# The fifth modulation round moved behind the first chunk's norm, and the second output projection moved ahead of the second query, in the prologue of a two-layer hybrid transformer kernel

## The chip, the cores and the metric

The kernel is one program on one core of a Trainium2 chip. The metric is device microseconds per execution. Three runs of the kernel before gave 2354.44, 2357.83 and 2358.13 us; their median is 2357.83 us.

The engines have these names in the profile: PE is the matrix engine (PEld its weight loads), DVE the vector engine, ACT the scalar engine, POOL the general one, which here issues the gathers, and SP the one that issues most weight loads. Each runs its own list of instructions in order; between engines only semaphores order the work.

## The reference

Two layers run over 256 latent tokens and 256 context tokens, width 1024. Each layer has an attention mixer and an expert retrieval (PEER), both behind a norm that a conditioning vector shifts and scales:

```python
for i in range(DEPTH):                       # 2 layers
    mod = jax.nn.silu(c) @ p['ada_w'] + p['ada_b']          # 6 rows of 1024: shift, scale, gate, twice
    mod_c = jax.nn.silu(c_ctx) @ p['ada_w'] + p['ada_b']    # the same for the context
    ...
    y, y_c = mixers[i % N_MIXERS](h, hc, ...)               # attention, ends with @ w_o
    xc = xc + cg_a * y_c
    hc = modulate(rmsnorm(xc, p['norm_ffn']), csh_f, csc_f)
    xc = xc + cg_f * peer_ffn(hc, *p['peer'])
    ...
def peer_ffn(h, w_query, sub_k1, sub_k2, u_tab, v_tab):
    q = (t @ w_query).reshape(nt, PEER_HEADS, 2, PEER_HALF_DIM)
    s1, s2 = q[:, :, 0] . sub_k1, q[:, :, 1] . sub_k2       # 128 scores each
    v1, i1 = lax.top_k(s1, 16); v2, i2 = lax.top_k(s2, 16)
    ...                                                     # best 16 of the 256 sums name 16 experts
    a = gelu(t . u_tab[ec]);  out = (gates * a) . v_tab[ec] # 16 rows of u and v gathered per token and head
```

## The kernel before

The 512 tokens are four chunks of 128, two of context and two of latents. For a chunk and a head, the 16 experts of each token are 16 gathers of 1 MB (a row of u and a row of v for 128 tokens); POOL issues them in one long loop, 768 in all, into places of a ring in `arena`. DVE takes the dot products with u as they land (`dots`, L2244), ACT turns these into weights (L1624, L1631), and PE adds up the v rows (L1369), which frees the place for a later gather.

What matters here is the prologue, before that stream runs. Its parts are these.

*Modulation.* Both layers' modulation is 6 rounds of 8 steps, numbered 0 to 47. Step n is one 1 MB load of weights by SP (`ada(n)` there, L478) and four products on PE (`ada(n)` there, products on L153). After the eight steps of a round DVE takes the sum out of bank 0 (`ada_rows`, L2019 and L2031), and POOL stores it to memory (`store_rows`, L148). Steps 40 to 47 are the sixth round. The places of their weights are few: 40, 43, 45 and 47 share one, 41, 44 and 46 another. So SP starts the load of step 43 only when PE has done step 40, that of 45 when it has done 43, and that of 47 when it has done 45. SP also loads the weights of the second query between 44 and 45.

*First context chunk.* The output projection of chunk 0 (`out_head(0, hd)`, L920) ends with head 7. DVE adds it to the stream (L2147, L2148), ACT squares it, DVE normalises it (`norm_rows`, L2035, L2036). PE turns it (`transposes`, L733), forms the first query (`first_query(0, 0)`, L773) and its scores (`score`, L781). DVE picks the 16 best twice and then the experts (`tops_now`, `choose_first`); the first gather waits for that.

*Second context chunk.* `out_head(1, hd)` projects it, two instructions for each of eight heads. Gathers 1, 2, 3 and 4 go to places that hold the projection's weights: they wait for heads 1, 3, 5 and 7 of it. Gather 5 waits for step 46 and gather 6 for step 47. Before gather 7 POOL stores the sixth round. DVE's order behind the first four dot products is `ada_rows(5)` (needs step 47), adding the second chunk (needs its projection), its norm; PE turns the normed chunk and forms two more queries.

On PE the order is written out by hand: steps 40 to 42, the turning of chunk 0, the first query and score, steps 43 and 44, four heads, the second query, steps 45 and 46, four heads, the second score, step 47, then the expert stream. On ACT `first_queries(1, 0)`, which copies the second query out, stands ahead of the first gates. POOL's list before the first gather ends with the store of the fifth round, the loads of the bias rows for the sixth, and a broadcast of the index row (L664).

Of the kernel before, what the change touches and what calls it, by code (L numbers as in the profile page):

```python
# [20 lines left out]
H = 8  # L21
# [8 lines left out]
LAYERS = 2  # L30
# [10 lines left out]
ADA_ROUNDS = MODW // ADA  # L41
# [41 lines left out]
class Kernel:  # L83
# [187 lines left out]
    def trunk(self):  # L271
# [4 lines left out]
        x, h, hT_at, bank, ident = self.x, self.h, self.hT_at, self.bank, self.ident  # L276
# [194 lines left out]
        with nc.Block() as block:  # L471
# [245 lines left out]
            def _(pe):  # L717
                def ada(n):
                    pe.wait_ge(ada_loaded[ada_place(n)], 16 * ada_turn(n))
                    if n % KD == 0 and n:  # L720
                        pe.wait_ge(bank_taken, n // KD)
                    self.ada_products(bank[0], n % KD, ada_slot(n), self.cs if n < 40 else self.cs_late).then_inc(ada_used, 1)
# [54 lines left out]
                def score(ci, keys):  # L777

                    for side in range(2):
                        at = (2 * side + ci) * NKEY  # L780
                        last = nc.tensor.matmul(S_BANK[:, at:at + NKEY], self.qT[:, side, ci * P:(ci + 1) * P], keys[:, side, :], start=True, stop=True)  # L781
                    return last

                def first_query(e, c, layer=0):

                    if c or e:
                        pe.wait_ge(q_copied, 18 * layer + 2 * c + e + (c and layer))
                    for side in range(2):
                        if c == 0:
                            pe.wait_ge(next_loaded, 48 + 48 * layer) if e else pe.wait_ge(wq_loaded[side], 16 + 240 * layer)  # L790
                        last = queries((next1 if layer else wq_next)[side] if e else self.wq[:, side], side, layer * CTX + c * P, P, e * P)
                    last.then_inc(q_done, 1)
# [122 lines left out]
                def out_head(c, hd, banks):  # L915

                    pe.wait_ge(o_copied, hd + 1)
                    pe.wait_ge(w_o_loaded[hd // 4], 32)
                    for n in range(2):
                        last = nc.tensor.matmul(banks[n][:], hT_at(hd, c * P, P), self.w_o_first[:, hd, n * 512:(n + 1) * 512], start=(hd == 0), stop=(hd == H - 1))  # L920
                        if c == 0 and hd == H - 1:
                            last.then_inc(y_done, 1)
                    if c and hd % 2:
                        last.then_inc(y_done, 1)
# [15 lines left out]
                        ada(n)  # L940

                out_head(0, H - 1, (bank[4], bank[7]))
                pe.wait_ge(silu_done, 2)
                for n in range(40, 43):
                    ada(n)
                pe.wait_ge(hf_ready, 1)
                transposes(0, h, (bank[6], bank[7]), ft_done)
                pe.wait_ge(ft_copied, 2)
# [1 line left out]
                pe.wait_ge(keys_loaded, 16)  # L950
                pe.wait_ge(q_copied, 1)
                score(0, self.keys).then_inc(sc_done, 1)
                for n in range(43, 45):
                    ada(n)
                for hd in range(4):
                    out_head(1, hd, (bank[6], bank[7]))
                first_query(1, 0)
                for n in range(45, 47):
                    ada(n)
                for hd in range(4, H):  # L960
                    out_head(1, hd, (bank[6], bank[7]))
                pe.wait_ge(q_copied, 2)
                pe.wait_ge(tops_done, 1)
                score(1, keys_next).then_inc(sc_done, 1)
# [460 lines left out]
            def _(act):  # L1425
# [30 lines left out]
                def first_rows(kd, stage):  # L1456

                    cs = slice(CC * kd, CC * kd + CC)
                    if stage == 0:
                        act.wait_ge((x_ctx_loaded, x_lat_loaded)[kd], 16)  # L1460
                        for c in range(CC * kd, CC * kd + CC):
                            squares(c, sq_done)
                    if stage == 1:
                        act.wait_ge(mean_done, kd + 1)
                        nc.scalar.activation(std[:, cs], var[:, cs], ACT.Sqrt).then_inc(sqrt_done, 1)
                    if stage == 2:
                        act.wait_ge(rstd0_done, kd + 1)
                        for c in range(CC * kd, CC * kd + CC):
                            nc.scalar.mul(h[:, c * D:(c + 1) * D], x[:, c, :], rstd[:, c:c + 1]).then_inc(h_ready, 1)
# [66 lines left out]
                def first_queries(e, c, layer=0):  # L1536
                    act.wait_ge(q_done, 32 * layer + 2 * c + e + 1 + 2 * (c and layer))
                    if c and layer:
                        act.wait_ge(sc_done, 20)
                    elif c:  # L1540
                        act.wait_ge(sc_done, e + 1)
                    elif layer:
                        act.wait_ge(sc_done, 17)
                    nc.scalar.copy(self.qT[:, :, e * P:(e + 1) * P], Q_BANK[:].rearrange("p (s n) -> p s n", s=2)[:, :, e * P:(e + 1) * P]).then_inc(q_copied, 1)
# [96 lines left out]
                act.wait_ge(rows_done, LAYERS * ADA_ROUNDS - 1)  # L1641
                first_queries(0, 0)
                first_rows(1, 1)
                first_queries(1, 0)
                gates(0)
                first_rows(1, 2)
                act.wait_ge(stored, 16 * NQ * (LAYERS * ADA_ROUNDS - 1))
                gated_identities(0, 0)
                group(0, 0)
# [354 lines left out]
            def _(dve):  # L2004
# [8 lines left out]
                def ada_rows(r):  # L2013

                    at = rows_of(r)
                    dve.wait_ge(rows_loaded[r % 2], 16 * NQ * (r // 2 + 1))
                    dve.wait_ge(ada_used, KD * (r + 1))
                    layer, i = ROUNDS[r]
                    ins = nc.vector.tensor_tensor(at, at, bank[0][:], ALU.add)  # L2019
                    if i == 1:  # L2020
                        ins.then_inc(bank_taken, 1)
                        dve.wait_ge(bank_taken, r + 1)
                        dve.sem_inc(rows_done, 1)
                        return
                    ins.then_inc(bank_taken, 1)
                    dve.wait_ge(bank_taken, r + 1)
                    dve.wait_ge(gains_loaded, 16 * NQ * (layer + 1))
                    first = ((SC_A, None, SC_F)[i] * D - i * ADA) // 512 * Q
                    part = at[first:first + 2 * Q]
                    gain = gains[(2 * Q if i == 0 else 0):(4 * Q if i == 0 else 2 * Q)]  # L2030
                    nc.vector.scalar_tensor_tensor(out=part, in0=part, scalar=1.0, in1=gain, op0=ALU.add, op1=ALU.mult).then_inc(rows_done, 1)  # L2031
# [95 lines left out]
                for u in range(H + 2):  # L2127
# [10 lines left out]
                        rotate(qk_ctx[(u + 1) % 2][1], bank[1], u + 1)  # L2138
                    if u >= 2:
                        ctx_out(u - 2)  # L2140
                ada_rows(LAYERS * ADA_ROUNDS - 2)

                def add_half(c, n, b, gate_row, done, value):

# [106 lines left out]
                add_mix(0, (bank[4], bank[7]), self.mix_rows[:, 0], y_done, (1, 2))  # L2251
                ffn_rstd(0)
                norm_rows(0, self.mix_rows[:, 1], self.gate_f, hf_ready)
                first_mean(1)
                dve.wait_ge(sc_done, 1)
                for side in range(2):
# [420 lines left out]
```

## Time and profile before

| what | value |
|---|---|
| runs | 2354.44, 2357.83, 2358.13 us |
| span of the profiled execution (the page gives no other time of it) | 2354.6 us |
| PE busy | 1642.6 us, 70% |
| DVE busy | 1551.2 us, 66% |
| POOL, ACT busy | 947.4 and 857.3 us, 40% and 36% |
| mean DMA rate | 393 GB/s |
| chain that ended last | DMA 45%, PE 27%, DVE 15% |

The profile is one execution. A share of busy time is a mean over stages that differ: through most of the span the gathers keep the DMA engines full, while in the first 350 us they do not. Times in rows are counted from the start of the span. A matmul of fp32 shows in the trace as two PE records, so one step of modulation is 8 records and one head of the projection 4.

### The profile page before, as it was taken

The numbers are of one execution on the slowest core, as the hardware profiler recorded it, in microseconds if no ns is written. First come the engines' busy times: TensorE is split into PE (matmuls) and PEld (weight loads), VectorE is DVE, ScalarE is ACT, GpSimd is POOL, SyncE is SP. The second block draws the span as 40 slices with busy tenths as digits, with TensorE's granted clock in tenths as the row PEclk, the third lists the DMA queues.
The fourth block names the chain that finished last, engine by engine and source line by source line (L and its number), as shares of the span: only waits on it lengthen the run. The fifth ranks groups of instructions, "written<-read, shape, count | busy, mean of one in ns | idle before, by whom it ended". The sixth has DMA issues, their size and how long they took to land.

```text
span 2354.6 us, 27362 instructions
## 1 busy us (share of the span) xinstructions
PE 1642.6 (70%) x9173; PEld 719.8 (31%) x9173; DVE 1551.2 (66%) x3640; ACT 857.3 (36%) x2552; POOL 947.4 (40%) x840
## 2 busy tenths in 40 slices
PE   7997887768777666868555655679787755555566
PEld 3644543323333222323111111125454311111111
DVE  1226676887766667877767665545767877766654
ACT  2223444436443333444423523233433333332322
POOL 1112343544454444544444444420243645444441
PEclk9998998988988788888787877689998887778768
DMA  9997899999999999999999999983699999999996
GB/s 399 377 371 293 336 397 419 421 421 411 421 421 419 420 419 420 419 420 420 420 418 408 420 422 421 421 342 134 241 388 412 420 421 421 421 422 421 421 421 289
DMA packets 140202, 925.82 MB, mean 393 GB/s; under 512 B 17031, under 2 KB 23975, under 8 KB 33310
## 3 DMA queue, kind: packets, MB, share of 16 engines
q0 software_dynamic: 112816, 807.16, 83.1%
q1 hardware_dynamic: 27102, 116.91, 12.4%
q8 instruction: 72, 1.18, 0.2%
q14 instruction: 68, 0.56, 0.1%
q10 hardware_dynamic: 144, 0.01, 0.0%
HBM read 922.87 MB, written 1.15 MB: 392 GB/s over the span
## 4 chain that ended last, share of the span: by engine, by line
DMA 45%; PE 27%; DVE 15%; issue 5%; ACT 4%; POOL 3%; SPq 0%; POOLq 0%; DVEq 0%; ACTq 0%
DMA arena<-in_uv,small 43%; PE bank L1369 11%; DVE arena L2244 8%; PE bank L773 3%; POOL arena L712 3%; PE bank L738 2%; ACT aux L1631 2%; PE bank L153 1%; PE bank L1160 1%; PE bank L920 1%; PE bank L1097 1%; PE bank L759 1%; DMA arena<-in_ada 1%; DVE aux L2166 1%; PE bank L750 1%
## 5 line engine op out<-in xcount | busy, mean ns | idle before, releaser
L712 POOL DMA_INDIRECT arena<-in_uv,small x764 | 900.9, 1179 | 1202.6 <-PE bank L1369 875.7
L1369 PE MATMUL bank<-arena,aux 64*64 64x512 f32 x5888 | 930.3, 780 | 637.7 <-ACT aux L1631 602.1
L2244 DVE CUSTOM_DVE_ANT_0 arena<-arena,h 128x1024 f32<-128x1024 f32 x764 | 920.9, 1226 | 481.2 <-DMA arena<-in_uv,small 458.6
L1369 PEld LDWEIGHTS bank<-arena,aux 64*64 64x64 f32 x5888 | 264.8, 174 | 1248.2 <-ACT aux L1631 713.5
L1624 ACT ACTIVATE small<-small 128x4 f32<-128x4 f32 (+2 forms) x208 | 43.0, 207 | 1144.7 <-DVE small L2244 1136.6
L1631 ACT ACTIVATE aux<-aux,small 128x64 f32<-128x64 f32 x768 | 207.3, 339 | 7.0 <-ACT small L1624 0.3
L1606 ACT ACTIVATE aux<-small 128x64 f32<-128x64 f32 x768 | 205.7, 339 | 11.3 <-issue 2.6
L773 PE MATMUL bank<-hT,aux 128*128 128x256 f32 (+1 forms) x752 | 163.9, 374 | 5.3 <-DMA aux<-in_w_query 2.5
L773 PEld LDWEIGHTS bank<-hT,aux 128*128 128x128 f32 x752 | 133.9, 196 | 49.4 <-issue 27.8
L1578 ACT ACT_TABLE_LOAD x67 | 86.0, 1283 | 1.2
L2244 DVE DVE_READ_ACCUMULATOR2_ANT small<- 128x1 f32 x768 | 63.4, 83 | 0.0
L148 POOL DMA_DIRECT2D mod_rows<-aux x24 | 12.4, 523 | 120.8 <-DVE aux L2031 71.0
L1595 ACT ACT_TABLE_LOAD x47 | 60.3, 1283 | 0.8
L153 PE MATMUL bank<-arena,aux 128*32 128x512 f32 x288 | 40.5, 675 | 15.1 <-DMA arena<-in_ada 8.4
L2164 DVE MAX8 aux<-bank 128x8 f32<-128x128 f32 x84 | 25.0, 298 | 35.5 <-PE bank L781 25.7
L738 PE MATMUL bank<-arena,hT 128*128 128x384 f32 x128 | 45.4, 515 | 4.1 <-ACT hT L1475 3.0
L759 PE MATMUL bank<-arena 128*128 128x256 f32 x192 | 44.8, 383 | 0.9 <-ACT h L1712 0.9
L759 PEld LDWEIGHTS bank<-arena 128*128 128x128 f32 x192 | 35.8, 190 | 11.7 <-issue 4.5
L2108 DVE TENSOR_TENSOR aux<-bank,aux 128x256 f32<-128x256 f32 x16 | 6.8, 425 | 48.3 <-ACT aux L1499 39.9
L2193 DVE TENSOR_TENSOR aux<-small 128x512 f32<-128x512 uint32 x46 | 31.8, 691 | 2.9
L2195 DVE TENSOR_TENSOR aux<-aux,small 128x512 f32<-128x512 f32 x46 | 31.8, 692 | 1.6
L738 PEld LDWEIGHTS bank<-arena,hT 128*128 128x128 f32 x128 | 25.6, 202 | 23.4 <-ACT hT L1475 4.2
(278 smaller groups left out, 1626.3 us busy)
## 6 DMA issues: line engine op xcount, KB each, us to landing
arena<-in_ada SPq DMA_DIRECT2D x36, 1024.0 KB, 9.9
aux<-in_w_query SPq DMA_DIRECT2D x43, 512.0 KB, 9.3
arena<-in_uv,small POOLq DMA_INDIRECT x764
arena<-in_w_head SPq DMA_DIRECT2D x16, 512.0 KB, 10.3
hT<-in_ada SPq DMA_DIRECT2D x7, 1024.0 KB, 8.5
arena<-in_w_qkv SPq DMA_DIRECT2D x3, 2048.0 KB, 8.5
h<-in_ada SPq DMA_DIRECT2D x5, 1024.0 KB, 12.9
arena<-in_w_o SPq DMA_DIRECT2D x4, 1024.0 KB, 10.0
```

The source lines that it names most:

```text
L153: last = self.nc.tensor.matmul(bank[s * Q:(s + 1) * Q, :], cs[:, k, :], weights[:, 2 * s:2 * s + 2, :], start=(k == 0), stop=(k == KD - 1))
L712: nc.gpsimd.indirect_dma_start(out=slot_at(pos), out_offset=None, in_=d["uv"][unit // FIRST], in_offset=bass.IndirectOffsetOnAxis(ap=self. ...
L738: last = nc.tensor.matmul(b[:, 0:HALF], hT_at(k, c * P, P), self.w_in[half][:, k, :], start=(k == 0), stop=(k == KD - 1))
L759: last = nc.tensor.matmul(b[:, half * 256:half * 256 + 256], wq_head[:, k, half * P:half * P + P], cT[:, k, at:at + 256], start=(k == 0), ...
L773: last = nc.tensor.matmul(Q_BANK[:, side * 256 + at:side * 256 + at + width], weights[:, k, :], hT_at(k, lo, width), start=(k == 0), stop= ...
L1369: last = nc.tensor.matmul(bank[2 * r + m][out:out + 64, :], self.dg[rr, (s + o) % 8, :], slot_at(at)[rr, cols], start=first, stop=False)
L1578: nc.scalar.activation(self.warm, self.iota[:, 0:1], ACT.Gelu).then_inc(warmed, 1)
L1595: nc.scalar.activation(self.gate[:, m % 4, :], self.top, ACT.Exp, bias=self.nb, accum_out=self.es).then_inc(gate_done, 1)
L1606: last = nc.scalar.mul(self.gid[:, k, :], self.ident2, self.gate[:, m % 4, g * GRP + k:g * GRP + k + 1])
L1624: nc.scalar.activation(self.w[:, n % 2, ks], self.a[:, n % 2, ks], ACT.Gelu).then_inc(gelu_done, 1)
L1631: nc.scalar.mul(self.dg[:, s % 8, :], self.gid[:, k % GRP, :], self.w[:, n % 2, k:k + 1]).then_inc(diag_ready, 1)
L2244: last = nc.vector.tensor_tensor_reduce(out=slot_at(at)[:, 0:D], in0=slot_at(at)[:, 0:D], in1=h[:, c * D:(c + 1) * D], scale=1.0, scalar=0 ...
```

## The change

PE: steps 40 to 42 go from before the norm of chunk 0 to behind the first score. Six heads of the second projection follow, then steps 43 and 44, the last two heads, steps 45 and 46, and only then the second query. DVE: `ada_rows` of the fifth round goes from before the first chunk's addition to behind its norm. ACT: `first_queries(1, 0)` goes behind the gates and the scaling of the latent chunks.

```diff
@@ PE
                 out_head(0, H - 1, (bank[4], bank[7]))
-                pe.wait_ge(silu_done, 2)
-                for n in range(40, 43):
-                    ada(n)
                 pe.wait_ge(hf_ready, 1)
                 transposes(0, h, (bank[6], bank[7]), ft_done)
...
                 score(0, self.keys).then_inc(sc_done, 1)
+                pe.wait_ge(silu_done, 2)
+                for n in range(40, 43):
+                    ada(n)
+                for hd in range(6):
+                    out_head(1, hd, (bank[6], bank[7]))
                 for n in range(43, 45):
                     ada(n)
-                for hd in range(4):
+                for hd in range(6, H):
                     out_head(1, hd, (bank[6], bank[7]))
-                first_query(1, 0)
                 for n in range(45, 47):
                     ada(n)
-                for hd in range(4, H):
-                    out_head(1, hd, (bank[6], bank[7]))
+                first_query(1, 0)
                 pe.wait_ge(q_copied, 2)
@@ ACT
                 first_rows(1, 1)
-                first_queries(1, 0)
                 gates(0)
                 first_rows(1, 2)
+                first_queries(1, 0)
                 act.wait_ge(stored, 16 * NQ * (LAYERS * ADA_ROUNDS - 1))
                 gated_identities(0, 0)
@@ DVE
-                ada_rows(LAYERS * ADA_ROUNDS - 2)
...
                 norm_rows(0, self.mix_rows[:, 1], self.gate_f, hf_ready)
+                ada_rows(LAYERS * ADA_ROUNDS - 2)
                 first_mean(1)
```

On PE, from the first score (L781 at the top) to the second (L781 at the end): L153 is a step of modulation (four rows a step), L920 the second projection (two a head), L773 the second query.

```order
 L781 MATMUL bank<-aux 128x128 x2
 L153 MATMUL bank<-arena,aux 32x512 x8
-L920 MATMUL bank<-arena,hT 128x512 x8
+L153 MATMUL bank<-hT,aux 32x512 x4
+L920 MATMUL bank<-arena,hT 128x512 x12
+L153 MATMUL bank<-arena,aux 32x512 x8
+L920 MATMUL bank<-arena,hT 128x512 x4
+L153 MATMUL bank<-arena,aux 32x512 x8
 L773 MATMUL bank<-hT,aux 128x128 x16
-L153 MATMUL bank<-arena,aux 32x512 x8
-L920 MATMUL bank<-arena,hT 128x512 x8
 L781 MATMUL bank<-aux 128x128 x2
```

Steps 40 to 42 now head this stretch, so the first L153 of 8 rows is steps 40 and 41 instead of 43 and 44; the projection is whole before steps 45 and 46, and the query is last.

On DVE, behind the last copy of the context attention (L2124): the addition of chunk 0 (L2146, L2147, numbered one lower than before), its norm (L2158 to L2036), and the fifth round's rows (L2019, L2031).

```order
 L2124 COPY hT<-bank 128x256 x2
+L2146 TENSOR_TENSOR bank<-bank,arena 128x512
+L2147 TENSOR_TENSOR x<-x,bank 128x512
+L2146 TENSOR_TENSOR bank<-bank,arena 128x512
+L2147 TENSOR_TENSOR x<-x,bank 128x512
+L2158 TENSOR_SCALAR small<-small 128x1
+L2160 RECIPROCAL small<-small 128x1
+L2035 SCALAR_TENSOR_TENSOR h<-x,small,arena 128x1024
+L2036 TENSOR_TENSOR h<-h,arena 128x1024
 L2019 TENSOR_TENSOR aux<-aux,bank 128x512
 L2031 SCALAR_TENSOR_TENSOR aux<-aux 64x512
```

The two rows of the fifth round stood ahead of these eight and now stand behind them. SP's and POOL's lists are unchanged.

## Rows read from the trace of the kernel before

**Rows 1.** The page: the span, and GB/s in 40 slices of the span.

```profile
span 2354.6 us, 27362 instructions
...
GB/s 399 377 371 293 336 397 419 421 421 411 421 421 419 420 419 420 419 420 420 420 418 408 420 422 421 421 342 134 241 388 412 420 421 421 421 422 421 421 421 289
```

**Rows 2.** Chain of waits, 190 to 270 us: start, duration, what.

```profile
190.36 3.57 PE bank L773 x32
...
195.78 3.65 PE bank L920 x8
...
200.22 8.34 DMA arena<-in_uv,small
...
209.82 0.61 DVE aux L2019
...
217.76 1.23 DVE h L2036
...
220.85 3.85 PE bank L773 x32
...
263.99 5.16 PE bank L738 x16
```

**Rows 3.** Timeline, 160 to 194 us: start, duration, engine, line, operation.

```profile
162.19 1.98 PE L920 MATMUL bank<-arena,hT 128*128 128x512 f32 x4
...
163.73 0.68 DVE L2147 TENSOR_TENSOR bank<-bank,arena 128x512 f32<-128x512 f32 x1
...
169.36 1.94 PE L153 MATMUL bank<-hT,aux 128*32 128x512 f32 x8 [1.43 <-DMA hT<-in_ada]
...
173.87 6.28 PE L773 MATMUL bank<-hT,aux 128*128 128x128 f32 x32 [0.68 <-ACT hT L1437]
...
181.37 1.92 PE L153 MATMUL bank<-arena,aux 128*32 128x512 f32 x16
...
183.22 7.13 PE L920 MATMUL bank<-arena,hT 128*128 128x512 f32 x16
...
188.76 0.17 DVE L2225 SCALAR_TENSOR_TENSOR small<-small 128x8 int32<-128x8 f32 x1
...
190.20 3.73 PE L773 MATMUL bank<-hT 128*128 128x128 f32 x32
```

**Rows 4.** Timeline of PE, 203 to 237 us.

```profile
204.27 1.06 PE L153 MATMUL bank<-arena,aux 128*32 128x512 f32 x8 [0.98 <-DMA arena<-in_ada]
...
210.83 6.49 PE L1369 MATMUL bank<-arena,aux 64*64 64x512 f32 x32 [5.50 <-ACT aux L1631]
...
219.03 1.09 PE L733 MATMUL bank<-ident,h 128*128 128x128 f32 x8 [1.72 <-DVE h L2036]
...
233.03 3.66 PE L1369 MATMUL bank<-arena,aux 64*64 64x512 f32 x32 [1.54 <-ACT aux L1631]
```

**Rows 5.** Timeline of POOL, 160 to 192 us.

```profile
164.33 2.06 POOL L148 DMA_DIRECT2D mod_rows<-aux  x4 [27.38 <-DVE aux L2031]
171.19 2.06 POOL L137 DMA_DIRECT2D aux<-in_ada_b  x4 [4.80 <-DMA mod_rows<-aux]
181.25 0.29 POOL L664 PARTITION_BROADCAST small<-small  x1 [8.01 <-issue]
190.01 1.19 POOL L712 DMA_INDIRECT arena<-in_uv,small  x1 [8.47 <-issue]
```

**Rows 6.** SP's load of step 45, issued 182.5: time to landing.

```profile
DMA to landing us min/median/max: 4.8/4.8/4.8
```

**Rows 7.** SP's load of step 47, issued 195.0: time to landing.

```profile
L478 SPq DMA_DIRECT2D arena<-in_ada x1: 327/327/327, 195.0 to 195.0; - x1
...
DMA to landing us min/median/max: 9.2/9.2/9.2
```

**Rows 8.** Windows: stretch, busy of PE, PEld, DVE, ACT, POOL, clock, DMA, GB/s.

```profile
206.00:208.00 2.00, 0.00 (x0) 0.00 (x0) 0.00 (x0) 0.00 (x0) 1.06 (x2) 0.58 0.93 262
...
216.00:218.00 2.00, 1.32 (x12) 0.25 (x4) 1.69 (x3) 1.69 (x3) 1.70 (x2) 0.86 0.54 98
```

## The prediction

> **What bounds the kernel now.** I read four views, from wide to narrow. The page's rate by slices shows some 420 GB/s in most slices from the seventh on, and less before, with 293, 336 and 397 GB/s in the fourth to sixth, 177 to 353 us [rows 1]. In the full slices the gathers set the pace, so a delay of the prologue ends up in the total unless the ragged slices absorb it. The chain of waits then shows what the prologue hangs on: PE's list up to the second projection (the second query 3.57 us and the last heads 3.65 us stand in it), then gather 3 at 200.22, which had waited for head 5 and lands after 8.34 us, then DVE's rows of the sixth round at 209.82, the second norm, ending at 218.99, and the next query at 220.85 [rows 2]. So in front of the stream two things meet on DVE at 209.8: the dot products of gathers 0 to 3, and step 47, which PE ended at 205.33 [rows 4]. The gather is late by 4.4 us, the step is early by as much. The timeline and the single loads give the durations below.
>
> **The change part by part.** Nothing is added; everything is the same work in another place.
>
> *Fifth round behind the norm (DVE).* The addition of chunk 0 began at 163.73, directly behind the round's rows; its projection, 162.19 to 164.17, has its first half ready near 163.1 [rows 3]. The gain is between nothing and 0.6 us; I take 0.5. The norm ends near 170.5.
>
> *Steps 40 to 42 behind the first score (PE).* Before the norm they filled a gap and cost at most a few tenths: step 42 ended at 171.30, when the normed chunk was just there. Now PE is idle from 164.2 to 170.7. The first query was slow already, 6.28 us against 3.73 for the same 32 records later [rows 3]; it can become 3.73 at the full clock or 7.46 at the half one. I keep 6.28. The products behind the first score began at 181.37 [rows 3]; now it is 180.9, 0.5 earlier.
>
> *POOL.* The round's rows now come at 171.9 instead of 163.8. Behind them on POOL stand the store (2.06), its wait (4.80), the bias loads (2.06), 8.01 until the broadcast runs and 0.29 for it: 17.2 us from the store's start to the broadcast's end, 164.33 to 181.54 [rows 5]. From 172.4 this ends at 189.6. The indices come at 188.4 (188.93 before, less 0.5), and a gather starts 1.1 behind them [rows 3, 5]. So the first gather is at 190.0 to 190.7: nothing to 0.7 late, and gathers 1 and 2 with it, where they are no longer the last wait.
>
> *Second projection ahead (PE).* A step is 0.96 us at the full clock (1.92 for two), a head 1.78 (7.13 for four) [rows 3]. From 180.9: three steps to 183.8, six heads to 194.5, steps 43 and 44 to 196.4, two heads to 200.0. Head 5 ends at 194.5 instead of 199.5: gather 3 can start near 195.3, 4.9 us earlier, and with 8.34 us its data are there at 203.6, the four dot products at 204.8.
>
> *What is late instead: steps 45 to 47.* Steps 40, 43, 45 and 47 take turns in one place. Step 40 is now done at 181.9, so the load of 43 starts about when that of 45 did before (182.5), and the chain behind the first score is one load longer. The load of 43 meets what that of 45 met, lands in some 5 us [rows 6] and hides behind the heads. Step 43 is done at 195.4 and the load of 45 starts at 195.5. With the gathers in flight that costs what the load issued at 195.0 cost, 9.2 us; alone it would cost 4.8 [rows 6, 7]. With one gather more ahead of it, 1 MB at 421 GB/s, it is 11.7. I take 9.2: 204.7, with 200.3 and 207.2 as ends. PE, out of work since 200.0, waits 4.7 us. Step 46's weights come 2.5 to 5 us later, near 208.
>
> An idle stretch like this halves the clock, from 2.4 to 1.2 GHz: PE stopped at 205.33, the clock was at half within the window of 206 to 208, and the next group took 6.49 us against 3.66 for the same 32 records; full speed came back in the window of 216 to 218 [rows 4, 8]. So I count steps 45 and 46 at 1.94 each [rows 3], to 206.6 and 209.9, and the second query at 5.0, between 3.73 and 6.28, to 214.9. Copy and score take 1.2, as from 180.15 to 181.37 before: 216.1. The load of 47 starts at 206.7 and lands by 215.9, no later; the step ends at 217.1 and DVE has the sixth round's rows at 217.2. Before it was at 209.8 [rows 2]: 7.4 us late. POOL's store of this round, and gather 7 behind it, go with it.
>
> The low end: loads at 4.8, full clock: steps 45 and 46 to 203.8, query 207.5, score 208.7, step 47 at 209.7, rows at 209.8, so not late at all. The high end: 207.2, 211.7, query 7.46 to 219.1, score 220.3, step at 1.94 to 222.2: 12.5 late.
>
> The Trainium skill, "DMA: Bandwidth & Descriptors", section "Queues, rings and completion order", says that a DMA engine takes turns between queues packet by packet. By that rule the load of 45 would run beside the gathers at half of 421 GB/s, 5.0 us, plus the 2.3 that the lone load needs beyond its 2.5 of data: an estimate of 7.3 instead of 9.2, and a total near 8 instead of 10. The row for the load at 195.0 speaks against an even share [rows 7].
>
> *Behind it.* DVE's addition and norm take the same 9.2 us (209.8 to 218.99), and all of it moves: the second chunk is turned at 226.4 instead of 219.03. PE has only the first group in between, 3.66 us to some 221, and idles about as long as it did at 205, so the two queries behind it begin at the half clock: 6.28 for one of them instead of 3.85 [rows 2, 3, 4], 2.4 us more; between nothing and 3.7. Before, the half clock fell on a group that nothing waited for.
>
> **The sum.** 7.4 and 2.4 are 9.8 us later at the third query, with ends of 0 and 16.2. From there the chain stays with PE's list, up to the latents' first projection at 263.99 [rows 2] and beyond, so I carry the delay whole. The profiled execution, 2354.6 us, would be 2364.4. The runs' median is 3.2 us above that span, and the same 9.8 on it gives 2368.
>
> **The rivals.**
>
> *Faster: the gathers decide.* Dot products done at 204.8 instead of 209.8 would move DVE, the norm and the stream by 5.0 us: 2353. It holds only if step 47 is done by 204.8. For: gather 3 is in the chain now. Against: loads of 45 and 47 follow one another from 195.5; even at 4.8 each and two steps of 0.96 that is 207.0, and between them stand query and score. Two landings of under 4 us would be needed.
>
> *No change: the ragged slices absorb it.* At 336 and 397 GB/s the slices from 235 to 353 us leave 12 and 3 us of the DMA unused against 421 [rows 1], more than the delay. If what sets the end there is bytes and not PE, the stream catches up, and 0 to 4 us remain: 2360. For: the chain is mostly DMA later. Against: gathers there are released by PE's groups, which the delay shifts.
>
> *POOL decides.* The 8.47 us ahead of the first gather could hold a load of code of its own, up to 7.5 of them [rows 5], hidden so far by the wait for indices. Then the first gather goes to some 198, gather 3 to 201.8, landing 210.1, dot products 211.4: 1.6 late, and 2.4 for the clock, 2362. Steps 45 to 47 then meet an empty DMA.
>
> **How the numbers follow.** My forecast 0.68, with its own range 2362 to 2374; absorbed 0.16; POOL 0.08; faster 0.08. A measurement here tells some 0.2%, 4.7 us, from no change. Slower by more: 0.66 of the forecast and half of POOL's, 0.70. Within: 0.02, 0.16 and the other half, 0.22. Faster: 0.08. The range goes from 2357, which leaves out the faster case and the lower part of the absorbed one, to 2375, near the high end.
>
> **What would show it.** Right: PE idle 4 to 6 us before the products of step 45, released by the load, at half clock behind it; gather 3 near 195; the DVE row of the sixth round released by PE's step 47 and not by dot products, near 217; the next query near 229, slower than 3.85. Wrong: step 45 without a wait, the sixth round's row at or before 210, the first gather later than 191, or the same delay at 230 us gone by 350.

## The result and the profile after

| | before | changed |
|---|---|---|
| median of five runs each | 2354.44 us | 2368.13 us |
| all runs | 2351.59 to 2358.13 | 2367.86 to 2372.32 |
| span of the profiled execution | 2354.6 us | 2366.3 us |

The ratio is 1.0060 with an interval of 1.0049 to 1.0072: the changed kernel is slower by 13.7 us, between 11.5 and 17.0. The forecast was 2368 us, 9.8 us over the kernel before. (Two further runs of the kernel before lowered its median from 2357.83 to 2354.44, so the forecast time was met although the forecast difference was too small.)

The page of the changed kernel: the span, and GB/s in 40 slices, as [rows 1].

```profile
span 2366.3 us, 27362 instructions
...
GB/s 399 379 313 306 297 399 419 421 420 413 421 421 413 421 419 420 419 420 420 421 419 415 421 421 421 421 340 157 225 377 418 419 421 422 421 422 421 421 421 288
```

The third slice fell from 371 to 313 GB/s and the fifth from 336 to 297, while the fourth rose from 293 to 306: in all, the prologue leaves more of the DMA unused. Counted against 421 GB/s, the third to sixth slices left some 40 us of it unused before and 52 after, an estimate from these rates; the difference is as large as that of the spans. From the seventh to the 26th slice no rate differs by more than 7 GB/s.

The chain of waits of the changed kernel, 183 to 282 us, beside [rows 2]: start, duration, what.

```profile
183.08 10.50 PE bank L920 x24
...
195.50 13.98 DMA arena<-in_ada
...
211.46 5.58 PE bank L773 x32
...
219.34 0.70 DVE aux L2019
...
227.35 1.24 DVE h L2036
...
231.13 6.00 PE bank L773 x32
...
276.36 5.16 PE bank L738 x16
```

Where gather 3 stood (200.22, 8.34 us) there now stands the load of step 46, 13.98 us long. Behind it the steps follow one on another, and the third query, which took 3.85 us, takes 6.00. The latents' first projection comes at 276.36 instead of 263.99: 12.4 us late.

The timeline of PE and DVE in the changed kernel, beside [rows 3] and [rows 4]; in brackets the idle time before and what ended it.

```profile
163.07 0.70 DVE L2146 TENSOR_TENSOR bank<-bank,arena 128x512 f32<-128x512 f32 x1 [4.27 <-PE bank L920]
...
173.09 5.99 PE L773 MATMUL bank<-hT,aux 128*128 128x128 f32 x32 [0.68 <-ACT hT L1437]
...
204.56 1.93 PE L153 MATMUL bank<-arena,aux 128*32 128x512 f32 x8 [5.49 <-DMA arena<-in_ada]
...
207.74 1.23 DVE L2243 CUSTOM_DVE_ANT_0 arena<-arena,h 128x1024 f32<-128x1024 f32 x1 [3.75 <-DMA arena<-in_uv,small]
...
209.52 1.94 PE L153 MATMUL bank<-arena,aux 128*32 128x512 f32 x8 [3.04 <-DMA arena<-in_ada]
211.39 5.64 PE L773 MATMUL bank<-hT 128*128 128x128 f32 x32
...
219.34 0.69 DVE L2019 TENSOR_TENSOR aux<-aux,bank 128x512 f32<-128x512 f32 x1 [10.37 <-PE bank L153]
...
220.08 3.66 PE L1369 MATMUL bank<-arena,aux 64*64 64x512 f32 x32 [0.89 <-DVE aux L2019]
...
228.63 1.82 PE L733 MATMUL bank<-ident,h 128*128 128x128 f32 x8 [4.89 <-DVE h L2036]
```

The reader is to see three long idle stretches of PE in place of one (5.50 us ahead of the group at 210.83 [rows 4]): 5.49 and 3.04 us for the weights of steps 45 and 46, and 4.89 us for the second norm. DVE, at 219.34, had been idle for 10.37 us, and what ended that was PE's step 47. The last of the four dot products was at 207.74, so it was no longer what DVE waited for.

POOL's timeline in the changed kernel, beside [rows 5].

```profile
172.23 2.05 POOL L148 DMA_DIRECT2D mod_rows<-aux  x4 [35.64 <-DVE aux L2031]
175.61 2.05 POOL L137 DMA_DIRECT2D aux<-in_ada_b  x4 [1.33 <-DMA mod_rows<-aux]
183.63 0.29 POOL L664 PARTITION_BROADCAST small<-small  x1 [5.98 <-issue]
188.95 1.19 POOL L712 DMA_INDIRECT arena<-in_uv,small  x1 [5.02 <-issue]
...
194.39 0.94 POOL L712 DMA_INDIRECT arena<-in_uv,small  x1 [1.77 <-PE bank L920]
```

The first gather (188.95) is not late, and gather 3 goes out at 194.39 instead of 200.22. Next come the time to landing of step 46's load, issued at 195.5, beside [rows 7], and one window of the changed kernel (columns as [rows 8]):

```profile
DMA to landing us min/median/max: 14.0/14.0/14.0
```

```profile
195.00:210.00 15.00, 6.47 (x25) 1.84 (x24) 4.76 (x8) 1.07 (x2) 1.26 (x2) 0.72 1.01 423
```

In these 15 us the DMA engines were full, at 423 GB/s, while PE was busy for 6.47. The mean granted clock there was 0.72.

### The profile page after: what moved, and what is told of

The parts are those of the page before. It is cut to its first block, busy times and chain, and to the rows that moved or that the text cites. A ratio compares the mean times of both kernels' runs of the same rounds, so it can differ in the third digit from the quotient of the medians.

```text
span 2366.3 us, 27362 instructions
## 1 busy us (share of the span) xinstructions
PE 1641.4 (69%) x9173; PEld 720.4 (30%) x9173; DVE 1551.6 (66%) x3640; ACT 853.4 (36%) x2552; POOL 935.4 (40%) x840
## 3 DMA queue, kind: packets, MB, share of 16 engines
q1 hardware_dynamic: 27102, 116.91, 12.4%
## 4 chain that ended last, share of the span: by engine, by line
DMA 46%; PE 25%; DVE 17%; issue 5%; ACT 4%; POOL 3%; SPq 0%; POOLq 0%; DVEq 0%; ACTq 0%
DMA arena<-in_uv,small 43%; PE bank L1369 10%; DVE arena L2243 8%; PE bank L773 3%; POOL arena L712 3%; PE bank L738 2%; ACT aux L1631 2%; PE bank L153 2%; DMA arena<-in_ada 1%; PE bank L920 1%; PE bank L759 1%; DVE aux L2165 1%; PE bank L1160 1%; PE bank L750 1%; PE bank L1211 1%
## 5 line engine op out<-in xcount | busy, mean ns | idle before, releaser
L712 POOL DMA_INDIRECT arena<-in_uv,small x764 | 889.2, 1164 | 1223.5 <-PE bank L1369 894.0
L773 PE MATMUL bank<-hT,aux 128*128 128x256 f32 (+1 forms) x752 | 164.0, 375 | 4.9 <-DMA aux<-in_w_query 2.6
L773 PEld LDWEIGHTS bank<-hT,aux 128*128 128x128 f32 x752 | 134.5, 198 | 48.7 <-issue 27.0
L148 POOL DMA_DIRECT2D mod_rows<-aux x24 | 12.4, 523 | 125.3 <-DVE aux L2031 80.4
L153 PE MATMUL bank<-arena,aux 128*32 128x512 f32 x288 | 42.2, 700 | 21.1 <-DMA arena<-in_ada 14.7
L2163 DVE MAX8 aux<-bank 128x8 f32<-128x128 f32 x84 | 25.0, 297 | 29.8 <-PE bank L781 21.4
L759 PEld LDWEIGHTS bank<-arena 128*128 128x128 f32 x192 | 35.8, 190 | 10.8 <-issue 3.9
L2195 DVE TENSOR_REDUCE small<-aux 128x32 f32<-128x512 f32 x46 | 31.6, 686 | 1.6
```

Source lines behind the costliest of these rows:

```text
L153: last = self.nc.tensor.matmul(bank[s * Q:(s + 1) * Q, :], cs[:, k, :], weights[:, 2 * s:2 * s + 2, :], start=(k == 0), stop=(k == KD - 1))
L712: nc.gpsimd.indirect_dma_start(out=slot_at(pos), out_offset=None, in_=d["uv"][unit // FIRST], in_offset=bass.IndirectOffsetOnAxis(ap=self. ...
L759: last = nc.tensor.matmul(b[:, half * 256:half * 256 + 256], wq_head[:, k, half * P:half * P + P], cT[:, k, at:at + 256], start=(k == 0), ...
L773: last = nc.tensor.matmul(Q_BANK[:, side * 256 + at:side * 256 + at + width], weights[:, k, :], hT_at(k, lo, width), start=(k == 0), stop= ...
```

## The experiments

My theory was the one of the prediction: the loads of steps 43 to 47 come one turn later, step 47 is late, DVE waits for it in front of the second norm, and the half clock adds to it. The rivals: one part of the change is harmless; the half clock is the whole cause; the place of the second query is.

All but the run with the gathers held back were timed over five rounds beside the kernel before. Each total is a difference of medians on the same chip; the ratio in brackets has its own interval and can differ from the total by some 1 us. For the traces two milestones are given, the start of DVE's rows of the sixth round and the end of the third query. Since the executions differ by up to 2.5 us ahead of the first score, both are counted from the first score's start (180.76 in the kernel before, 179.69 in the changed one).

| run | total against before, us (ratio, interval) | sixth round's rows, us behind first score | third query's end, the same |
|---|---|---|---|
| kernel before | | 29.0 | 43.9 |
| changed kernel | +13.7 (1.0060, 1.0049 to 1.0072) | 39.7 | 57.4 |
| steps alone | +10.6 (1.0048, 1.0035 to 1.0061) | 37.5 | 52.5 |
| projection alone | +12.0 (1.0050, 1.0036 to 1.0064) | 36.7 | 54.4 |
| 43, 44 behind three heads | +6.2 (1.0024, 1.0015 to 1.0033) | 32.0 | 47.0 |
| clock kept | +8.7 (1.0041, 1.0027 to 1.0054) | 36.9 | 51.9 |
| query in the gap | +10.0 (1.0038, 1.0025 to 1.0050) | 35.8 | 53.7 |
| own place for 43 | +9.3 (1.0040, 1.0025 to 1.0055) | 34.4 | 51.8 |
| rows behind norm | +6.4 (1.0027, 1.0018 to 1.0036) | 39.5 | 49.5 |
| query last alone | +0.4 (1.0000, 0.9990 to 1.0010) | 26.8 | 44.3 |
| query last, clock kept | +0.2 (1.0000, 0.9990 to 1.0010) | 27.4 | 42.4 |

In every row the total is 0 to 3.1 us above what the third query's end has lost against 43.9. But a trace is one execution and a total a median: the traced execution of "43, 44 behind three heads" took 2356.27 us where the median is 2360.94, those of "projection alone" and "query in the gap" 2369.39 and 2369.67 where the medians are 2366.79 and 2364.36.

**Steps 40 to 42 and the fifth round moved, nothing else.**

```diff
@@ PE, against the changed kernel
                     ada(n)                       # 40 to 42
-                for hd in range(6):
-                    out_head(1, hd, (bank[6], bank[7]))
                 for n in range(43, 45):
                     ada(n)
-                for hd in range(6, H):
+                for hd in range(0, 4):
                     out_head(1, hd, (bank[6], bank[7]))
+                first_query(1, 0)
                 for n in range(45, 47):
                     ada(n)
-                first_query(1, 0)
+                for hd in range(4, H):
+                    out_head(1, hd, (bank[6], bank[7]))
@@ ACT: first_queries(1, 0) ahead of gates(0), as before
```

> The kernel before with one part of the change: steps 40 to 42 behind the first score on PE and the fifth round behind the norm on DVE; projection and second query stay where they were. Theory of the loads (the load of step 43 cannot start before step 40, so each step 43 to 47 comes one load later): the loads of 43 and 44 start near 181.4 and land near 186.3 and 189.4, PE waits for them some 6 us, heads 0 to 3 end near 197.4, the query at 201, heads 4 to 7 at 210; gather 3 goes out near 207 and its data are there near 215.5, DVE takes the sixth round's rows near 216.7 instead of 209.8. Total 7 to 9 us over the kernel before. Rival, that only the order of projection and query costs time: no difference from the kernel before.

The timeline of that run's PE and DVE:

```profile
186.37 1.06 PE L153 MATMUL bank<-arena,aux 128*32 128x512 f32 x8 [3.23 <-DMA arena<-in_ada]
...
189.97 1.94 PE L153 MATMUL bank<-arena,aux 128*32 128x512 f32 x8 [2.54 <-DMA arena<-in_ada]
...
216.12 1.23 DVE L2243 CUSTOM_DVE_ANT_0 arena<-arena,h 128x1024 f32<-128x1024 f32 x1 [5.75 <-DMA arena<-in_uv,small]
...
217.27 0.68 DVE L2019 TENSOR_TENSOR aux<-aux,bank 128x512 f32<-128x512 f32 x1
```

PE waited for steps 43 and 44 as foretold, and the third query ends 8.6 us later than before. The total is 10.6 us up; the interval, 8.2 to 14.4 us, reaches the expected 7 to 9 with its lower end. This part is not harmless. What DVE waits for last here is gather 3, held back by the late heads (5.75 us idle before its dot product), and not step 47, which had ended at 214.42.

**The projection ahead and the second query last, nothing else.**

```diff
@@ PE, against the changed kernel: steps 40 to 42 back ahead of hf_ready
+                pe.wait_ge(silu_done, 2)
+                for n in range(40, 43):
+                    ada(n)
                 pe.wait_ge(hf_ready, 1)
...
-                pe.wait_ge(silu_done, 2)
-                for n in range(40, 43):
-                    ada(n)
                 for hd in range(6):
@@ DVE: ada_rows(LAYERS * ADA_ROUNDS - 2) ahead of add_mix(0, ...), as before
```

> The kernel before with the other part alone: steps 40 to 42 and the fifth round as before, but six heads ahead of steps 43 and 44, two behind, then 45 and 46, the second query last (ACT's copy of it as in the change). Theory of the loads: weights of 43 and 44 are long there, but 43 is used only behind six heads, near 192, so the load of 45 starts near 193 instead of 182.5 and lies beside the gathers: step 47 ends near 217 to 218, 1 to 2 us before the changed kernel's 219.2. Total 9 to 12 us over the kernel before. Rival, that moving steps 40 to 42 is what costs: no difference from the kernel before.

The timeline of that run's PE:

```profile
202.35 1.94 PE L153 MATMUL bank<-arena,aux 128*32 128x512 f32 x8 [5.84 <-DMA arena<-in_ada]
207.31 1.93 PE L153 MATMUL bank<-arena,aux 128*32 128x512 f32 x8 [3.02 <-DMA arena<-in_ada]
...
215.53 1.06 PE L153 MATMUL bank<-arena,aux 128*32 128x512 f32 x8
```

These are the same two waits as in the changed kernel, about as long, though steps 40 to 42 stand where they stood. So either part costs most of the loss by itself. Both push step 43 back, one by making its load late, the other by putting six heads ahead of it; but the delay then reaches DVE in two ways, through the heads and gather 3 in the run before, through the loads of 45 and 46 and step 47 here. The costs, 10.6 and 12.0, do not add to 13.7.

**Steps 43 and 44 behind three heads.**

```diff
-                for hd in range(6):
+                for hd in range(0, 3):
                     out_head(1, hd, (bank[6], bank[7]))
                 for n in range(43, 45):
                     ada(n)
-                for hd in range(6, H):
+                for hd in range(3, H):
```

> The changed kernel with steps 43 and 44 behind three heads instead of six (five heads follow them). Theory of the loads: step 43 is done near 189.3 instead of 194.5, so the load of 45 starts 5 us earlier and PE's heads hide more of it; step 47 ends near 210 instead of 219.2, the third query loses less or nothing to the half clock. Total 0 to 3 us over the kernel before, 9 to 12 under the changed kernel. Rival, that the half clock behind PE's idle stretches sets the loss: 3 to 5 us under the changed kernel. Rival, that the place of the second query does: no difference from the changed kernel.

Its chain of waits:

```profile
195.32 14.11 DMA arena<-in_uv,small
...
210.69 0.61 DVE aux L2019
```

The rows are 7.7 us earlier than in the changed kernel, and the total falls by 7.5 to +6.2. That is more than the 0 to 3 expected. What stands last now is gather 3 again. It takes 14.11 us, although it went out 2.7 us earlier behind the first score than in the kernel before (16.8 us against 19.5); in this trace it lies beside the loads of 45 to 47. In this execution the third query ends only 3.1 us late. The other half of the 6.2 us is not in this trace, and its cause stays open.

**The clock kept at its full level.** `rehearse(bank, n)` is n matmuls of the identity; their results are not used.

```diff
-                for n in range(45, 47):
+                rehearse(bank[1], 22)
+                for n in range(45, 46):
+                    ada(n)
+                rehearse(bank[1], 14)
+                for n in range(46, 47):
                     ada(n)
                 first_query(1, 0)
...
                 combine(0, 0)
+                rehearse(bank[4], 20)
                 pe.wait_ge(hf_ready, 2)
```

> The changed kernel with matmuls of the identity into free banks where PE waits: 22 before step 45, 14 before step 46, 20 before the second chunk is turned (0.23 us each at the full clock). Their results are not used. It keeps PE busy so that the clock stays at its full level. Theory of the loads: steps 45 and 46 still wait for their weights, but take 0.96 instead of 1.94 us, the second query 3.73 instead of 5.64, the third 3.85 instead of 6.00: 5 us under the changed kernel, 7 to 8 over the kernel before. Rival, that the clock is the whole cause: no difference from the kernel before. Rival, that the clock lies beside other waits: no difference from the changed kernel.

The timeline of that run's PE:

```profile
208.05 1.07 PE L153 MATMUL bank<-arena,aux 128*32 128x512 f32 x8 [0.59 <-DMA arena<-in_ada]
...
209.04 3.84 PE L773 MATMUL bank<-hT 128*128 128x128 f32 x32
...
226.31 3.84 PE L773 MATMUL bank<-hT,aux 128*128 128x128 f32 x32 [0.73 <-ACT hT L1442]
```

The granted clock was 1.00 from 195 to 240 us. Both queries are at their full speed, and the third ends 5.5 us earlier than in the changed kernel (51.9 against 57.4). The total goes from 1.0060 to 1.0041, some 4.5 us; the two intervals overlap at their ends. By these figures the clock is about a third of the loss; that it is not the whole is clear, since the lower end of what is left, 1.0027, is well above 1.

**The second query where PE waited.**

```diff
                 for hd in range(6, H):
                     out_head(1, hd, (bank[6], bank[7]))
+                first_query(1, 0)
                 for n in range(45, 47):
                     ada(n)
-                first_query(1, 0)
```

> The changed kernel with the second query put where PE waited, ahead of steps 45 and 46 instead of behind them. Theory of the loads: the query fills 3.7 of the 5.5 us in which PE waited for step 45 and no longer stands between 46 and 47. Step 46 still waits for its weights to near 209.5, step 47 waits for its own to near 212.5; DVE has the sixth round's rows near 213.7 instead of 219.3. Total 5 to 6 us under the changed kernel, 7 to 8 over the kernel before. Rival, that the query's place is the cause: no difference from the kernel before. Rival, that the query is hidden by the loads anyway: no difference from the changed kernel.

The rows came 3.9 us earlier, not 5 to 6. Steps 46 and 47 and the score between them ran at the half clock (0.50 from 208 to 216 us), in that run's timeline:

```profile
210.55 1.94 PE L153 MATMUL bank<-arena,aux 128*32 128x512 f32 x8 [3.67 <-DMA arena<-in_ada]
212.42 1.22 PE L781 MATMUL bank<-aux 128*128 128x128 f32 x4
214.23 1.94 PE L153 MATMUL bank<-arena,aux 128*32 128x512 f32 x8 [0.59 <-DMA arena<-in_ada]
```

The place of the query is worth some 4 us of the 13.7 by the medians, though the two intervals just overlap; the rest stays, and step 46 waits for its load all the same.

**The second query last, nothing else moved.**

```diff
@@ PE, against the kernel before
                 for hd in range(4):
                     out_head(1, hd, (bank[6], bank[7]))
-                first_query(1, 0)
                 for n in range(45, 47):
                     ada(n)
                 for hd in range(4, H):
                     out_head(1, hd, (bank[6], bank[7]))
+                first_query(1, 0)
@@ ACT: first_queries(1, 0) behind first_rows(1, 2), as in the change
```

> The kernel before with nothing moved but the second query, to behind the second projection (and ACT's copy of it as in the change): steps 40 to 42 and the fifth round as before, then 43 and 44, four heads, 45 and 46, four heads, second query, second score, 47. The chain of loads is as short as before and the projection ends 3.6 us earlier. Theory of the loads: gather 3 goes out near 196.6 instead of 200.2, its dot product ends near 206 instead of 209.7, step 47 near 205.5: 2 to 4 us under the kernel before. Rival, that the query behind the projection makes step 47 late by itself: 2 us or more over the kernel before. Rival, that the loads then share with gather 3 what it gained: no difference.

DVE had the rows 2.2 us earlier; the third query ended no earlier, and the total, foretold 2 to 4 us lower, did not move. The timeline shows why:

```profile
207.70 5.36 PE L1369 MATMUL bank<-arena,aux 64*64 64x512 f32 x32 [3.67 <-ACT aux L1631]
...
215.90 1.97 PE L733 MATMUL bank<-ident,h 128*128 128x128 f32 x8 [2.84 <-DVE h L2036]
...
218.54 5.52 PE L773 MATMUL bank<-hT,aux 128*128 128x128 f32 x32 [0.67 <-ACT hT L1437]
```

From the start of the turning to the end of the third query it took 8.2 us here (215.90 to 224.06) and 5.7 before (219.03 to 224.69 [rows 2, 4]): 2.5 us more, which is the whole lead.

**A place of its own for step 43.** It lies in the latent half of `h`, which is also scratch for ACT's squares of the stream: SP starts the load behind these, and ACT's scaling of the latents waits until step 43 is done.

```diff
-            return (4, 5, 6, 4, 5, 4, 5, 4)[n - 40]
+            return (4, 5, 6, 7, 5, 4, 5, 4)[n - 40]
-            return ada_slots[8 if n > 7 and ada_place(n) == 7 else ada_place(n)]
+            return ada_slots[9 if n == 43 else 8 if n > 7 and ada_place(n) == 7 else ada_place(n)]
...
+                sp.wait_ge(sq_done, 2 * CC)
                 for n in range(43, 45):
                     ada(n)
...
                         act.wait_ge(rstd0_done, kd + 1)
+                        if kd:
+                            act.wait_ge(ada_used, 44)
```

> The changed kernel with a place of its own for the weights of step 43 (the latent half of h, which nothing holds at that time), so that its load need not wait for step 40, nor that of 45 for step 43; the order on PE is the changed kernel's, and all of the computation is there. Theory of the loads: step 45's weights are there when its turn comes, near 199; only step 46 waits, its load going out near 195.5 and landing near 205 to 207; step 47 ends near 213, rows near 213.5 instead of 219.3. Total 5 to 7 us under the changed kernel. Rival, that the order of PE's work and not the places sets the delay: no difference from the changed kernel.

The timeline of that run's PE:

```profile
199.72 1.07 PE L153 MATMUL bank<-arena,aux 128*32 128x512 f32 x8
205.92 1.94 PE L153 MATMUL bank<-arena,aux 128*32 128x512 f32 x8 [5.13 <-DMA arena<-in_ada]
```

With PE's order untouched step 45 no longer waits, only step 46 does, and the rows come 5.3 us earlier; the total is some 4.7 us under the changed kernel by the ratios (5 to 7 were expected, and the intervals overlap at their ends). So the turns of the places, and not the order by itself, make step 45 wait. That step 46 waits because its place takes turns with 44 in the same way was not tried.

**DVE's rows of the sixth round behind the second norm.**

```diff
@@ DVE
                 dots(0, 0, range(GRP))
-                ada_rows(LAYERS * ADA_ROUNDS - 1)
...
                 norm_rows(1, self.mix_rows[:, 1], self.gate_f, hf_ready)
+                ada_rows(LAYERS * ADA_ROUNDS - 1)
@@ ACT
-                first_queries(1, 0)
...
                 ffn_norm(1)
+                first_queries(1, 0)
```

> The changed kernel with DVE's rows of the sixth round behind the second chunk's addition and norm instead of ahead of them (and ACT's copy of the second query behind its part of that norm). PE's order and all loads are the changed kernel's. Theory, that the delay reaches the stream because DVE waits for step 47 in front of the norm: the norm ends near 218 instead of 228.6, the second chunk is turned directly behind the first group, near 224, at the full clock; the third query ends 7 to 8 us earlier than in the changed kernel, and the total is 7 to 8 us under it. Rival, that DVE is held by the dot products or PE's own list sets the pace: 0 to 2 us under the changed kernel.

The timeline of that run's DVE and PE:

```profile
215.17 1.23 DVE L2036 TENSOR_TENSOR h<-h,arena 128x1024 f32<-128x1024 f32 x1
218.58 0.69 DVE L2019 TENSOR_TENSOR aux<-aux,bank 128x512 f32<-128x512 f32 x1 [2.18 <-PE bank L153]
...
224.73 3.84 PE L773 MATMUL bank<-hT,aux 128*128 128x128 f32 x32 [0.72 <-ACT hT L1437]
```

Step 47 is as late as ever, but the norm no longer waits for it. The third query ends 7.9 us earlier (49.5 against 57.4) and the total is 1.0027 instead of 1.0060, about 7.5 us. So somewhat over half of the delay reaches the stream through DVE's wait; 2.15 of the 7.9 us are the third query at the full clock. What stays, 6.4 us, is by this trace PE's own list: the first group still stands behind step 47 and the rows, and the second chunk is turned behind the group, at 222.91, though its norm had ended at 216.40. That remainder was not varied.

**Gathers held back.** One execution.

```diff
                     elif pos < 4:
                         pool.wait_ge(y_done, 3 + pos)
+                        if n == 1:
+                            pool.wait_ge(ada_used, 47)
```

> The changed kernel with gathers 1 to 3 (and all behind them) held back on POOL until step 46 is done; nothing else moves. Theory, that the loads of steps 45 and 46 were slow because they shared the DMA with gathers: the load of 45 lands in 5 to 7.5 us instead of 9.9, that of 46 in 6 to 9 instead of 14.0, and step 46 ends near 204 instead of 211.4; the gathers then land late, near 215, so that the total changes little. Rival, that these loads are slow by themselves: 9.9 and 14.0 us as before.

The landing of step 46's load in that run, issued at 195.0, and PE's steps 45 and 46:

```profile
DMA to landing us min/median/max: 7.0/7.0/7.0
```

```profile
199.05 1.06 PE L153 MATMUL bank<-arena,aux 128*32 128x512 f32 x8 [0.43 <-DMA arena<-in_ada]
202.06 1.07 PE L153 MATMUL bank<-arena,aux 128*32 128x512 f32 x8 [1.95 <-DMA arena<-in_ada]
```

The loads of 45 and 46 landed in 4.8 and 7.0 us instead of 9.9 and 14.0. So they are slow because they share the DMA with gathers; the run holds gathers 1, 2 and 3 together and does not tell which of them matters. Step 47 then ends 29.8 us behind the first score, against 39.5 in the changed kernel and 24.6 in the kernel before: of the 14.9 us by which the change makes it late, 9.7 come from sharing with the gathers and the half clock that these waits bring. In exchange the gathers were late: DVE's dot products held the rows to 217.06, and the one time was 2364.18 us.

**The second query last, with the clock kept.** The results of the added matmuls are not used.

```diff
+                rehearse(bank[4], 14)
                 combine(0, 0)
+                rehearse(bank[4], 18)
                 pe.wait_ge(hf_ready, 2)
```

> The kernel before with the second query last (as in the run of that alone) and PE kept busy in the two waits around the first group: 14 matmuls of the identity ahead of the group and 18 behind it, into a bank that nothing reads, results not used. In the run without them DVE had the sixth round's rows 3.1 us earlier than before, but the third query took 5.52 us at the half clock instead of 3.85 and ended only 0.7 us earlier. Theory, that the half clock took back the gain: the third query takes 3.85 again and ends near 221.5 instead of 224.7; total 2.5 to 3.5 us under the kernel before. Rival, that the gain is lost further on, where the gathers fill the DMA: no difference from the kernel before although the third query ends earlier.

The third query took 3.84 us again and ended 1.5 us earlier than in the kernel before (3.4 by the traces' own times, since this execution was ahead by 1.8 at the first score). No gain is to be seen in the total; but the interval is 2.4 us to either side, so a gain of 1.5 is not excluded, and the run does not decide between theory and rival. Its chain of waits further on shows what becomes of the lead:

```profile
217.49 3.85 PE bank L773 x32
...
271.81 10.04 DMA h<-in_uv,small
...
309.77 9.82 DMA arena<-in_uv,small
...
348.36 17.45 DMA arena<-in_uv,small
```

In the kernel before, gathers go out at the same places at 275.35, 310.89 and 348.21, and take 8.98, 9.35 and 18.71 us. So the lead, 3.5 us with what this execution had from its start, is 1.1 at the second gather and gone at the third; when the third lands it is 1.1 again. Between the first two, 1.1 us went into the slower landing, as the rival has it. Another 1.4 was lost on PE at the half clock. This is its group behind the first gather, in the kernel before and then in this run:

```profile
286.50 1.95 PE L1369 MATMUL bank<-arena,aux 64*64 64x512 f32 x16 [3.47 <-ACT aux L1631]
...
284.01 3.69 PE L1369 MATMUL bank<-arena,aux 64*64 64x512 f32 x16 [4.53 <-ACT aux L1633]
```

With work done earlier and data landing later, PE was idle for 4.53 us instead of 3.47; the granted clock was 0.50 from 284 to 288 us, and 1.00 in the kernel before. That is one execution of each.

## Why the prediction was right

The direction and the mechanism were right; the size was too small, 9.8 us where 13.7 came, and the interval of 11.5 to 17.0 leaves the 9.8 out. That the time of 2368 us was met within half a microsecond is luck: the forecast started from a median of 2357.83, 3.4 us above that of all five runs, and this made up for most of the missing delay. By its steps:

- *Fifth round behind the norm.* 0.5 us was taken. The addition began 1.2 us behind its head's start instead of 1.5, so 0.3.
- *First query.* 5.99 us against the 6.28 that was kept.
- *POOL.* Up to 0.7 us late was foretold; it was on time. The store's wait was 1.33 us instead of the 4.80 taken over, with the DMA otherwise idle (4 GB/s from 172 to 176 us, against 396 from 166 to 171.5 in the kernel before), and the gap ahead of the broadcast 5.98 instead of 8.01.
- *Projection.* Six heads took 10.57 us (10.7 foretold), and gather 3 went out at 194.39 (195.3).
- *Where gather 3 lands.* This term was mis-sized. It was given the 8.34 us of [rows 2], 203.6; it landed at 207.7, after 13.4. All of its lead but one microsecond went into the DMA. The sum does not use this term, since step 47 came later still.
- *Loads of 45 and 46.* 9.2 us was taken for 45, it took 9.9. By the Trainium skill's rule of taking turns between queues ("DMA: Bandwidth & Descriptors", "Queues, rings and completion order") the estimate was about 7.3, and the trace does not agree with an even share: from 195.5 to 204.5 us the queue of the gathers moved 2.40 MB and that of the loads 1.38. For 46 the text had "near 208"; it landed at 209.5, after 14.0 us. That it is sharing is shown by the run with the gathers held.
- *From 45 to the rows.* Both steps were at the half clock, the query took 5.64 us (5.0), and step 47 came at 219.2 (217.1). The rows were 9.6 us late by the traces' own times (10.7 counted from the first score) where 7.4 stood in the sum. This is the term that was too small, by 1.5 us for step 46's landing and 0.6 for the query.
- *Half clock behind it.* 2.4 us for the third query; it was 2.15. The sum left out the turning of the second chunk, 2.50 us from its start to that query instead of 1.82: 9.6, 0.7 and 2.15 make the 12.4 us of the traces. The run that kept the clock puts it at some 4.5 us altogether.
- *Carried whole.* The delay was 12.4 us at the third query's end by the two traces, 12.4 at the gather that goes out at 360.57 instead of 348.21, and 11.7 in the span. Hardly anything absorbed it, and the rival of the ragged slices fell. For a lead the same was not shown: the two runs that won some 2 us at the rows won nothing that can be measured.

The rival "the gathers decide" fell with step 47 at 219.2, and "POOL decides" with the first gather at 188.95.

## What to carry to other kernels

When steps take turns in few buffers, the time that counts is the one at which a buffer is given back: moving a step behind other work also moves the start of the next load into its place, which may then fall into a busier stretch. Before moving work up on one engine, ask what the transfers that it releases will collide with; here gather 3 went out 4.8 us earlier behind the first score and took 5.0 us longer. And a delay in front of a saturated stream can come out in full, even where the stretch between leaves the DMA partly idle.

## What the runs showed that I had not expected

- The half clock can eat a small gain: with the second query last alone, rows 2.2 us earlier came to nothing at the third query, which took 5.52 us instead of 3.84. PE had waited 3.67 us ahead of the group and 2.84 ahead of the second chunk. In the run that kept the clock there, the next long wait took part of the gain in the same way.
- The clock did not fall behind the same idle time in every stretch. In the kernel before PE stopped at 205.33, and the mean of the window of 206 to 208 was 0.58 [rows 8]; in the changed kernel PE stopped at 223.74, the clock was still 1.00 in the window of 226 to 228, and the mean of the next was 0.71:

```profile
226.00:228.00 2.00, 0.00 (x0) 0.00 (x0) 1.93 (x2) 1.31 (x2) 1.69 (x2) 1.00 0.96 377
228.00:230.00 2.00, 1.37 (x7) 1.37 (x8) 1.86 (x8) 0.36 (x1) 0.76 (x2) 0.71 0.99 394
```

- The gap ahead of the first broadcast on POOL was 8.01 us in the kernel before and 5.98 in the changed one, for the same instruction. In the traces of the ten other runs it was 5.77 to 6.42, so the 8.01 on which the prediction's step for POOL stands is the exception.
